# A reordered first stage and expert routing by counting on unscaled logits in a two-layer encoder with mixture of experts

## The diff under test

Two stages are changed. In the first stage the gains of the two norms are loaded and turned first, and the 8 rows of the small gains are loaded after the root table and turned between units 1 and 2 of the first projection. Units 4, 5 and 6 are converted around the norm instead of behind the tables, and the latent norms' reciprocal and scaling come ahead of the tables and the rotation of k. Sine, exponential and lambda move behind units 8 to 12.

In the routing the logits are left without the norm's factor. For each expert the kernel counts how many of the other experts of the token are greater (or equal and earlier), and the mask is a count below two; the two argmax searches go. h is multiplied by the gain alone (its first half ahead of the last turns of x), the norm's factor enters in the two parts of the split, and h_hi and h_lo are made in halves of 512 columns, the second h_lo half after the first picks. The difference for the gates, its exponential, and the overflow flag come later, ScalarE reads the flag behind the experts instead of ahead of them, and the filler matmuls ahead of the ranks go from 18 to 5. The two squares of the last norm of this kind write to other buffers.

```diff
...
                         if place.tile + j == MOE_TILE + 5 and place.e is None:
-                            sp.wait_ge(h_split, TOKS)
+                            sp.wait_ge(h_split, 2 * TOKS)
...
                     sc.wait_ge(x_added, 4 * k)
                 else:
                     sc.wait_ge(x_loaded[0], 16)
-                chain(sc.activation(h[:, 0, :], x[:, 0, :], ACT.Square, scale=D ** -0.5, accum_out=mean_sq[:, 0:1]))
+                to = squares_junk[0] if k == 2 * DEPTH - 1 else h[:, 0, :]
+                chain(sc.activation(to, x[:, 0, :], ACT.Square, scale=D ** -0.5, accum_out=mean_sq[:, 0:1]))
                 sc.wait_ge(sq_ready, k + 1)
...
                 sc.activation(lat_sd[:, :, :], lat_sq[:, :, :], ACT.Sqrt, bias=eps_t[:, 0:1]).then_inc(lat_sd_ready, 1)
-                high(place, range(8, 12))
+                if l == 0:
+                    high(place, [8])
+                    sc.wait_ge(angles, 1)
+                    sc.activation(sines[:, 0, :, :], angle[:, :, :], ACT.Sin)
+                    sc.activation(sines[:, 1, :, :], angle[:, :, :], ACT.Sin, scale=0.5).then_inc(sines_ready, 1)
+                high(place, range(9 if l == 0 else 8, 12))
+                if l == 0:
+                    sc.wait_ge(dots, 1)
+                    sc.activation(lam_exps[:, :, :], lam_dots[:, :, :], ACT.Exp).then_inc(lam_exp, 1)
...
-            for norm_w in (norm_mix, norm_ffn, mla_q_norm, mla_kv_norm, da_subln):
-                rows = norm_w.shape[0] * norm_w.shape[1] // P
-                sc.dma_start(gain_rows[at:at + rows, :],
+            for i, norm_w in enumerate((norm_mix, norm_ffn)):
+                sc.dma_start(gain_rows[i * DEPTH * KC:(i + 1) * DEPTH * KC, :],
                              norm_w.rearrange("l (c p) -> (l c) p", p=P)).then_inc(gain_rows_loaded, 16)
-                at += rows
             sc.wait_ge(consts, CONSTS)
             root_table()
+            at = 0
+            for norm_w in (mla_q_norm, mla_kv_norm, da_subln):
+                rows = norm_w.shape[0] * norm_w.shape[1] // P
+                sc.dma_start(few_rows[at:at + rows, :],
+                             norm_w.rearrange("l (c p) -> (l c) p", p=P)).then_inc(few_rows_loaded, 16)
+                at += rows
             sc.wait_ge(gains_ready, 1)
             turn_x(0, 0)
             high(Place(0, 0), [0], REST)
             turn_x(0, 1)
             high(Place(0, 0), range(1, 4), REST)
+            high(Place(0, 0), [4, 5])
             norm(0)
-            sc.wait_ge(angles, 1)
-            sc.activation(sines[:, 0, :, :], angle[:, :, :], ACT.Sin)
-            sc.activation(sines[:, 1, :, :], angle[:, :, :], ACT.Sin, scale=0.5).then_inc(sines_ready, 1)
-            sc.wait_ge(dots, 1)
-            sc.activation(lam_exps[:, :, :], lam_dots[:, :, :], ACT.Exp).then_inc(lam_exp, 1)
-            high(Place(0, 0), [4, 5])
             attention(0)
...
             sc.wait_ge(routed_ps, 1)
-            for t in range(TOKS):
-                sc.wait_ge(h_ready, ROUTED_H + 2 * (t + 1))
-                sc.activation(h_hi[:, t, :], h[:, t, :], ACT.Copy).then_inc(h_hi_ready, 1)
-            sc.wait_ge(router_d, 1)
-            sc.activation(rs["e"][:, :], rs["d"][:, :], ACT.Exp).then_inc(router_exp, 1)
+            sc.wait_ge(r_ready, 2 * DEPTH)
+            for half in range(2):
+                for t in range(TOKS):
+                    part = slice(half * 512, (half + 1) * 512)
+                    sc.wait_ge(h_ready, ROUTED_H + 2 * half + t + 1)
+                    sc.activation(h_hi[:, t, part], h[:, t, part], ACT.Copy, scale=norm_r[:, t:t + 1]).then_inc(h_hi_ready, 1)
...
+                if e0 == 0:
+                    sc.wait_ge(router_d, 1)
+                    sc.activation(rs["e"][:, :], rs["d"][:, :], ACT.Exp).then_inc(router_exp, 1)
...
+            experts(MOE_UNIT, MOE_TILE, DENSE_STEPS, DENSE_STEPS * TOKS, 0)
+            root_table()
             sc.wait_ge(flag_ready, 1)
             some_over = sc.value_load(over_i[0:1, 0:1], min_val=0, max_val=1)
...
+                to = squares_junk[1] if k == 2 * DEPTH - 1 else h[:, 1, :]
+                ve.tensor_tensor_reduce(to, x[:, 1, :], x[:, 1, :], 1.0 / D, 0.0, ALU.mult, ALU.add,
                                         mean_sq[:, 1:2]).then_inc(sq_ready, 1)
+                if k < 2 * DEPTH - 1:
+                    norm_root(k)
+                    ve.wait_ge(r_ready, k + 1)
+            def norm_root(k):
                 ve.wait_ge(sd_ready, k + 1)
                 ve.reciprocal(norm_r[:, :], norm_sd[:, :]).then_inc(r_ready, 1)
-                ve.wait_ge(r_ready, k + 1)
-            def scaled():
+            def gained(half):
                 ve.wait_ge(gain_loaded[0], 16)
-                for g in range(4):
-                    t, half = g // 2, g % 2
+                ve.wait_ge(x_added, 4 * (2 * DEPTH - 2) + 2 * half + TOKS)
+                for t in range(TOKS):
                     part = slice(half * 512, (half + 1) * 512)
-                    ve.scalar_tensor_tensor(out=h[:, t, part], in0=x[:, t, part], scalar=norm_r[:, t:t + 1],
-                                            in1=gain[0][:, part], op0=ALU.mult, op1=ALU.mult).then_inc(h_ready, 1)
+                    ve.tensor_tensor(h[:, t, part], x[:, t, part], gain[0][:, part], ALU.mult).then_inc(h_ready, 1)
+            def split(half):
+                ve.wait_ge(r_ready, 2 * DEPTH)
+                for t in range(TOKS):
+                    part = slice(half * 512, (half + 1) * 512)
+                    ve.wait_ge(h_hi_ready, 2 * half + t + 1)
+                    ve.scalar_tensor_tensor(out=h_lo[:, t, part], in0=h[:, t, part], scalar=norm_r[:, t:t + 1],
+                                            in1=h_hi[:, t, part].bitcast(F32), op0=ALU.mult, op1=ALU.subtract).then_inc(h_split, 1)
...
-                low(place, range(AHEAD if l else RING, 8))
+                low(place, range(AHEAD if l else 7, 8))
+                ve.wait_ge(lat_sd_ready, l + 1)
+                chain(ve.reciprocal(lat_r[:, :, :], lat_sd[:, :, :]))
+                for t in range(TOKS):
+                    for i, (a, n) in enumerate(((0, Q_RANK), (Q_RANK, KV_RANK))):
+                        ins = ve.tensor_scalar(latent[:, t, a:a + n], rest[:, t, a:a + n], lat_r[:, t, i:i + 1], None, ALU.mult)
+                ins.then_inc(lat_ready, 1)
+                low(place, [8])
                 if l == 0:
                     tables()
                 scaled_tables()
                 ve.wait_ge(v_copied, 2 * l + 1)
                 for t in range(TOKS):
                     chain(rotate(k_pe[:, t, :].unsqueeze(1), rest[:, t, Q_RANK + KV_RANK:].unsqueeze(1), t, 1, ROPE // 2, DA_DIM))
-                ve.wait_ge(lat_sd_ready, l + 1)
-                chain(ve.reciprocal(lat_r[:, :, :], lat_sd[:, :, :]))
-                for t in range(TOKS):
-                    for i, (a, n) in enumerate(((0, Q_RANK), (Q_RANK, KV_RANK))):
-                        ins = ve.tensor_scalar(latent[:, t, a:a + n], rest[:, t, a:a + n], lat_r[:, t, i:i + 1], None, ALU.mult)
-                ins.then_inc(lat_ready, 1)
-                low(place, range(8, 12))
+                low(place, range(9, 12))
+                if l == 0:
+                    ve.wait_ge(lam_exp, 1)
+                    ve.tensor_tensor(lam_diff[:, :], lam_exps[:, 1, :], lam_exps[:, 0, :], ALU.subtract).then_inc(lam_ready, 1)
                 rotate_da(l, 0, q_rot, (2, 3))
                 ve.wait_ge(lat_turned, 2 * l + 2)
                 at = NORM_ROWS + Q_ROWS + l
                 ve.tensor_scalar(ckT[:, :], bank[1][:, 0:S], gain_cols[:, at:at + 1], None, ALU.mult).then_inc(ckT_ready, 1)
+                if l == 0:
+                    ve.wait_ge(lam_spread, 1)
+                    for i in range(DEPTH):
+                        ins = ve.tensor_scalar(neg_lam[:, i:i + 1], bank[7][:, 2 * P + i:2 * P + i + 1], -lambda_init(i), None, ALU.add)
+                    ins.then_inc(lam_done, 1)
                 low(place, range(12, 14))
...
+                    if n == 0 and l == DEPTH - 1:
+                        gained(0)
+                        ve.tensor_tensor(earlier_no[:, :, :], expert_no[:, 0, :].unsqueeze(1).to_broadcast([P, EXPERTS, EXPERTS]),
+                                         expert_no[:, 0, :].unsqueeze(2).to_broadcast([P, EXPERTS, EXPERTS]), ALU.is_lt)
                     turn_x(2 * l + 1, n)
...
-            n = NORM_ROWS + Q_ROWS + KV_ROWS
-            ve.tensor_copy(gain_cols[:, 0:n], bank[7][:, 0:n])
-            for l in range(DEPTH):
-                ins = ve.tensor_scalar(gain_cols[:, n + l:n + l + 1], bank[7][:, n + l:n + l + 1], 1.0 - lambda_init(l), None, ALU.mult)
-            chain(ins)
+            chain(ve.tensor_copy(gain_cols[:, 0:NORM_ROWS], bank[7][:, 0:NORM_ROWS]))
             ve.sem_inc(gains_ready, 1)
             turn_x(0, 0)
             low(Place(0, 0), [0], REST)
```

(155 more changed lines are left out.)

## The computation

```python
for l in range(2):                      # x is 256 tokens x 1024, float32
    h = rmsnorm(x, norm_mix[l])
    da_q, da_k, da_v, c_q, c_kv, k_rope = split(h @ w_in[l])   # 512, 512, 512, 256, 128, 32 columns
    # differential attention on rotated q and k, with lam = exp(sum(q1*k1)) - exp(sum(q2*k2)) + lambda_init
    # and latent attention: q from rmsnorm(c_q, mla_q_norm), k and v from rmsnorm(c_kv, mla_kv_norm)
    x = x + concat([o_da, o_ml]) @ w_out[l]
    h = rmsnorm(x, norm_ffn[l])
    if l == 0:
        x = x + swiglu(h, ffn_w_gate, ffn_w_up, ffn_w_down)    # width 2816
    else:
        logits = h @ router                                    # 8 experts
        top_v, top_i = top_k(logits, 2)
        gates = softmax(top_v)
        x = x + sum(gates[i] * swiglu(h, gate[e], up[e], down[e]) for the two chosen e)   # width 3584
return rmsnorm(x, norm_final)
```

## Baseline

| what | value |
|---|---|
| time, median of 3 | 1430.29 us (1430.27 to 1432.1) |
| the profiled execution's own time | 1429.84 us |
| its span | 1428.0 us |
| granted TensorE clock, mean | 0.992 |
| PE busy | 1390.2 us (97%) |
| DVE busy | 1156.5 us (81%) |
| ACT busy | 998.1 us (70%) |
| chain that ended last | PE 93%, DVE 3%, ACT 2%, issue 1% |

### Profiler output for the unedited kernel

The page is one execution under the profiler, slowest core; times in us unless marked ns, Lnnn a source line. Parts: engine busy times, 40 slices in busy tenths (PEclk is TensorE's granted clock), DMA queues, the critical chain, the costliest instruction groups (busy, mean ns, idle before and its releaser), DMA issues.

```text
span 1428.0 us, 18457 instructions
## 1 busy us (share of the span) xinstructions
PE 1390.2 (97%) x6520; PEld 1153.7 (81%) x6520; DVE 1156.5 (81%) x1349; ACT 998.1 (70%) x1273; POOL 1.6 (0%) x13
## 2 busy tenths in 40 slices
PE   7889999999999999999999999999999999999997
PEld 6668788888678888888888888888888888888885
DVE  5776555457777998998899899799989979999996
ACT  6285444344666887787877787787878878877785
POOL 0000000000000000000000000000000000000000
PEclk9999999999999999999999999999999999999999
DMA  9305544464166999999799999899989989998970
GB/s 336 119 1 200 213 178 176 137 244 146 60 236 233 395 376 342 374 384 375 285 398 374 351 372 381 320 342 386 378 328 390 383 318 349 393 380 321 392 284 31
DMA packets 153424, 416.97 MB, mean 292 GB/s; under 512 B 4575, under 2 KB 9229, under 8 KB 145421
## 3 DMA queue, kind: packets, MB, share of 16 engines
q1 hardware_dynamic: 153276, 416.10, 78.1%
q10 hardware_dynamic: 80, 0.02, 0.0%
HBM read 415.05 MB, written 1.05 MB: 291 GB/s over the span
## 4 chain that ended last, share of the span: by engine, by line
PE 93%; DVE 3%; ACT 2%; issue 1%; DMA 0%; ACTq 0%; DVEq 0%
PE psum L1436 29%; PE psum L1438 29%; PE psum L1437 28%; PE psum L1653 2%; PE psum L1734 1%; PE psum L1639 1%; PE psum L1615 1%; DVE w_lo L946 1%; PE psum L1803 0%; PE psum L1802 0%; PE psum L1526 0%; ACT arena L702 0%; DVE neg_max L1077 0%; PE psum L1572 0%; PE psum L1562 0%
## 5 line engine op out<-in xcount | busy, mean ns | idle before, releaser
L946 DVE TENSOR_TENSOR w_lo<-raw,w_hi 128x1024 fp32r<-128x1024 f32 (+2 forms) x454 | 527.5, 1208 | 86.2 <-ACT w_hi L611 82.5
L611 ACT ACTIVATE w_hi<-raw 128x1024 fp32r<-128x1024 f32 (+2 forms) x454 | 461.9, 1051 | 127.2 <-PE psum L1438 124.8
L946 DVE TENSOR_TENSOR w_lo<-arena,w_hi 128x1024 fp32r<-128x1024 f32 x336 | 392.6, 1220 | 30.0 <-ACT w_hi L611 27.2
L611 ACT ACTIVATE w_hi<-arena 128x1024 fp32r<-128x1024 f32 x336 | 345.7, 1059 | 46.8 <-PE psum L1438 44.4
L1436 PE MATMUL psum<-w_hi,g_hi 128*128 128x512 f32 x928 | 367.5, 396 | 1.8 <-DVE g_hi L977 1.8
L1437 PE MATMUL psum<-w_lo,g_hi 128*128 128x512 f32 x928 | 361.4, 389 | 0.0
L1438 PE MATMUL psum<-w_hi,g_lo 128*128 128x512 f32 x896 | 349.6, 390 | 0.0
L1436 PE MATMUL psum<-w_hi,y_hi 128*128 128x512 f32 x568 | 222.3, 391 | 1.1 <-DVE y_lo L1146 1.1
L1438 PE MATMUL psum<-w_hi,y_lo 128*128 128x512 f32 x568 | 221.5, 390 | 0.0
L1437 PE MATMUL psum<-w_lo,y_hi 128*128 128x512 f32 x568 | 221.1, 389 | 0.0
L1436 PEld LDWEIGHTS psum<-w_hi,g_hi 128*128 128x128 f32 x928 | 174.8, 188 | 37.4 <-DVE g_hi L977 2.3
(11 more groups left out here) (212 smaller groups left out, 886.6 us busy)
## 6 DMA issues: line engine op xcount, KB each, us to landing
raw<-in_moe_w_gate SPq DMA_DIRECT2D x28, 2048.0 KB, 9.7
raw<-in_moe_w_up SPq DMA_DIRECT2D x28, 2048.0 KB, 10.0
arena<-in_moe_w_up SPq DMA_DIRECT2D x28, 2048.0 KB, 10.1
arena<-in_moe_w_down SPq DMA_DIRECT2D x28, 2048.0 KB, 9.5
arena<-in_moe_w_gate SPq DMA_DIRECT2D x28, 2048.0 KB, 9.6
raw<-in_moe_w_down SPq DMA_DIRECT2D x28, 2048.0 KB, 9.4
raw<-in_w_in SPq DMA_DIRECT2D x6, 2048.0 KB, 12.8
raw<-in_ffn_w_gate SPq DMA_DIRECT2D x5, 2048.0 KB, 7.6
```

The costliest lines, as they stand in the source:

```text
L611: sc.activation(dst, src, ACT.Copy).then_inc(hi_ready, 1)
L946: ve.tensor_tensor(lo, src, hi, ALU.subtract).then_inc(lo_ready, 1)
```

## Timing with the edit

The kernel needs nearly the same time, 0.37% less.

The changed kernel takes 1426.63 us (median; 1424.41 to 1430.32), the kernel before 1431.81 us (1430.27 to 1434.95) on the same chips. The ratio is 0.9963, with an interval of 0.9954 to 0.9972: 5.2 us faster, less than half of the 11.3 us forecast, and above the range of 1415.5 to 1424.0 us.

A forecast was written before the change was run, and what follows sets the result against it. The prediction took TensorE, busy for 97% of the span, to bound the kernel. It summed 8.6 us from the first stage and net 2.7 us from routing and ending to 11.3 us, giving 1419.0 us, range 1415.5 to 1424.0.

The forecast's parts named there:

- nothing later would take a gain back: Whole kernel after the two changed stages: TensorE bounds it, so gains there were expected to stay; expert stage forecast 0.
- First stage: Start to the turns of x: shorter waits of TensorE and less slow clock, 8.6 us in all.
- The wait for the gains: First stage: TensorE idles 2.25 us for the last small gain; 1.0 us counted, as x and first weights must land.
- The conversion of unit 4: First stage: TensorE's idle time of 1.87 us for this conversion goes whole.
- The latents' wait of 3.42 us: First stage: TensorE's idle time for the latent norms, behind the tables on VectorE, goes whole, 3.42 us.
- The slow clock behind the gaps: First stage: without the two gaps, 2.3 us of slow clock come back; granted clock was 0.76 around the third gap.
- Routing, forecast 3.5 us ahead of the ending: Turns of x to the first expert matmul: forecast 3.5 us shorter.
- the picks 3.9 us sooner: Routing: first pick forecast near 435.0 instead of 438.22, as six wider operations replace two argmax searches; 3.2 us.
- The first copy of the gather: Routing: the copy waited until 441.80 for the flag and its load; with both gone TensorE gets 0.9 us.
- the 0.6 us that the forecast gave to the slow clock: Routing: a loss of 0.6 us, since TensorE stands idle where filler matmuls ran.
- The flag load on the ending: Ending: the flag load now stands bare there, a loss of about 0.8 us.
- The rival told for no gain: TensorE waits in order at moved points, clock drops, 1430.5 us; chances 0.03 for within 0.2%, 0.02 for slower.

## Review

### Why the gain was half of the forecast

**The main cause.** The gain is halved by 9.0 us that the expert stage lost (973.1 to 982.2 us), and the cause is two changed tile sizes, not the reordering or the counting. The change enlarges the tiles gain_cols and spare by 64 bytes a partition each. Before, the low part of the gathered tokens, g_lo, lay a multiple of 256 bytes behind their high part, g_hi, which is called in step here; now it lies 128 bytes further on. The matmul behind one on (w_lo, g_hi) then starts after 232 ns, and the matmul behind one on (w_hi, g_lo) after 234 ns, instead of 227 ns; these are medians over 896 triples of passes. With the two tile sizes put back the changed kernel took 1418.49 us (ratio 0.9915) and its expert stage 973.1 us. With only the two sizes changed in the kernel before, it took 1441.46 us (ratio 1.0086) and its expert stage 982.2 us. With the tile between them back at its old place and g_lo still out of step it took 1426.89 us and its expert stage 982.6 us; with g_lo another 128 bytes on, in step again, 1414.76 us and 972.1 us.

**Where the forecast failed.** It said that nothing later would take a gain back, and summed only what the instruction streams showed. Two declarations of the change that issue no instruction, and are not among the printed lines of the diff, were left out of account, so the expert stage had a term of zero, without a reason given, where it measured +9.0 us. With that term added to the forecast of 1419.0 us it would have been 1428.0 us, against 1426.63 us measured; with the sizes put back, 1418.49 us was measured. That this lies so near the forecast is in part luck, for several terms of the sum were off, in both directions.

**First stage, forecast 8.6 us, measured 8.4 us.** The sum came out, by terms that were off in both directions; in the other five executions with the changed first stage it gave 8.0 to 10.4 us. The wait for the gains fell from 2.25 us to 0.21 us, and the first projection began 2.06 us earlier (12.27 to 10.21 us), not the 1.0 us forecast. The conversion of unit 4 was forecast to give 1.87 us; it gave nothing on balance, since VectorE now reached the positions 1.59 us ahead of their transfer and TensorE paid 1.80 us at unit 1. Unit 4 began 2.06 us earlier (25.32 to 23.26 us), which is the gain of unit 0 and no more. The latents' wait of 3.42 us went whole. The slow clock behind the gaps was forecast to give 2.3 us and gave about 3.4 us, an estimate from two stretches: the granted clock rose from 0.83 to 1.00 between 20 and 30 us, which is 1.7 us, and from 0.76 to 1.00 between 41 and 48 us, which is another 1.7 us. Units 4 to 11 took 25.3 us instead of 32.5 us. By unit 12 the kernel was 9.3 us ahead (57.86 to 48.56 us). A half-clock stretch of 3.4 us at 70 us, behind 1.5 us of idle TensorE, came anew in the attention, and 8.4 us of the lead were left behind it.

**Routing, forecast 3.5 us ahead of the ending, measured 4.3 us.** The mask came at 423.0 us, 14.1 us behind the turns of x, instead of 18.0 us (435.4 - 417.4), and the picks 3.9 us sooner on the same count, where 3.2 us were forecast. The first copy of the gather no longer waited for the flag; from the first pick to the first expert matmul it was 5.9 us instead of 6.3 us, where 0.9 us less 0.6 us for the slow clock were forecast. The 4.3 us are the best of six executions, and the others gave 1.6 to 3.0 us. What differs between them is the clock: at 1.2 GHz for 6.8 us the stage took 22.9 us, at 1.2 GHz for 10.2 us (three executions) 24.1 to 24.3 us, and for 13.7 us (two executions) 25.6 us. So the 0.6 us that the forecast gave to the slow clock were too few in five of the six.

**The flag load on the ending, forecast 0.8 us, measured 0.8 us.** ScalarE stood 0.90 us between the root table and the first square, which had been 0.12 us apart before, and the ending went from 10.36 to 11.14 us.

**The rival told for no gain** was new in-order waits in TensorE's stream. One of them came, 1.80 us at unit 1; those at lambda and at the second half of h_lo did not, and the loss that did come was none of them. The time given for this rival, 1430.5 us, is also 0.3 us short of its own terms: 1419.0 us with 8.6 and 3.2 us back is 1430.8 us.

### What to carry to other kernels

Read the declarations of a diff as closely as its instructions: a tile that grows moves every tile behind it, and a matmul whose operand has moved is a changed matmul. Where two stationary operands, those that are loaded into TensorE, take turns (a high and a low part), try a distance between them that is a multiple of 256 bytes, as in the fast kernels here. When a stage without changed code gets slower, compare the mean duration of its matmul lines before looking for a wait. Work moved ahead of another's wait meets its own transfers sooner, so a gap that is closed at one place should be looked for at the next transfer.

### What the runs showed of the hardware

How operand tiles lie against each other changes the pace of TensorE. From start to start it was 227 ns with g_lo at 339 or 340 times 256 bytes from g_hi (four kernels, three layouts), 232 and 234 ns in two of three lines at 128 bytes more than 339 times 256 (three kernels, two layouts), and 228, 229 and 236 ns at 64 bytes more (one kernel). No other distance was tried, so that 256 bytes is the period rests on these. With all tiles 128 bytes later the pace stayed at 227 ns. The idle column shows nothing of it (0.0 for these lines before and after); the mean durations do (389 to 396 ns and 390 to 397 ns).

The Trainium skill, page "TensorE: Matmul & The Clock Gate", section "Back-to-back issue gap", says that in a stream of weight loads and matmuls the spacing is set by both. The traces agree in this: g_lo enters these matmuls through its loads alone, and its place moved the spacing from 227 to 232 and 234 ns. That page of the Trainium skill has 131 ns for 512 columns; the traces show 227 ns for 512 float32r columns, and the measured number decides.

Which pair has to be in step is not settled by an experiment. At 128 bytes the two slow lines are those behind which the load goes from g_hi to g_lo and from g_lo to g_hi, while the line behind which g_hi is loaded again stays at 227 ns. The 48 matmuls on (w_hi, g_lo) that are followed by one on (w_hi, y_hi), both of whose operands kept their places, went from 227 to 234 ns too. The gather matmuls, whose streamed operand pick lay 128 bytes out of step with the loaded t_hi and t_lo, stayed at a median of 120 ns. All three point to loads that follow each other, not to a load beside the operand that streams through (w_hi, w_lo or pick), but no run moved g_hi or the weight rings alone. Why the chip does this is open too.
